# One in-projection pass for all eight prompt tiles, and sample routing spread over the first gathers

### Which function is being tuned?

```python
h = _rmsnorm(x, norm_mix)
z = h @ w_in                            # 1024 -> 2816 columns
x = x + _merge(retention(z), gate(z), sliding_window_attention(z), w_out)

def _peer_tokens(h, w_q, keys, u_tab, v_tab):     # x = x + _peer(_rmsnorm(x), ...)
    q = (h @ w_q).reshape(T, 8, 2, 128)
    s = einsum('tpsd,psnd->tpsn', q, keys)
    s1, i1 = top_k(s[:, :, 0], 16); s2, i2 = top_k(s[:, :, 1], 16)
    cand = s1[..., :, None] + s2[..., None, :]    # 256 sums a head
    sc, sel = top_k(cand, 16)                     # 16 experts a head
    gate = softmax(sc)
    u = u_tab[eidx]                               # 128 experts a token
    act = gelu(einsum('td,tpkd->tpk', h, u))
    return einsum('tpk,tpkd->td', gate * act, v_tab[eidx])
```

### What does the change do?

Tile 1 no longer has a pass of its own through `w_in`: each of the six slices is used for all prompt tiles while it is in place, and ten loads of slices are made where there were fourteen. Of the in-projection of prompt tiles only two groups (tile 1, the two slices left over from the sample) still stand before slot G0, behind the sample's query products. A prompt group is one PSUM bank of eight products (one slice of one tile). The other 46 are laid over slots G0 to G0 + 119. One weight place in the ring moves to its seventh buffer, which no sample choice uses. Tile 1's front moves from slots 4 to 115 after G0 to slots 63 to 125, with its query products one side a slot where they had 2.5. The second half of the sample's routing moves from slots 139 to 162, before the first choice, to G0 + 1 to G0 + 26. VectorE's first 70 additions go to `x`, before 6. The sample's small products of attention and state are issued over several slots.

```diff
-    load=4, rope=(8, 9, 10, 11), rota=12, ... q=51, q_per=2.5, wide=1, cand=(100, 103), ... gate=(115,))
+    load=63, rope=(66, 66, 66, 67), rota=67, ... y=86, y_per=4, x_load=78, x1=90,
+    ms=90, rstd=91, h=91, hT=92, hT_copy=92, q=93, q_per=1, side=(101, 105, 109, 113), cand=(117, 119), sc_per=2,
+    width=(121,), exp_gate=(121,), rank=(122,), pick=(((122, 122, 123), (123, 124, 124)),), gate=(125,),
+    wide=(1,), route_wide=(0,))
...
-    ... q=110, q_per=2, wide=0, cand=(131, 147), sc_per=1, width=(132, 151), ... gate=(135, 162))
+    ... q=110, q_per=2, side=(122, 130, G0 + 1, G0 + 6),
+    cand=(131, G0 + 11), sc_per=1, width=(132, G0 + 17), exp_gate=(140, G0 + 18), rank=(144, G0 + 21),
+    pick=(((133, 133, 133), (134, 134, 134)), ((G0 + 20, G0 + 21, G0 + 22), (G0 + 23, G0 + 24, G0 + 25))),
+    gate=(135, G0 + 26), wide=(0, 1), route_wide=(0, 1))
...
-Z_SLICES = ((0, 1, 4, 5, 2, 3), (2, 3, 0, 1, 4, 5), (4, 5, 0, 1, 2, 3))
-Z_LOADS = ((0, 1, 2, 3, 4, 5), (4, 5, 6, 7, 8, 9), (8, 9, 10, 11, 12, 13))
-W_SLOT = (0, 1, 2, 3, 0, 1, 4, 0, 1, 0, 1, 0, 1, 0)
-Z_PASSES = ((0,), (1,), tuple(range(2, TILES)))
-Z_SLOTS = (((9, 11), (14, 17), (19, 21), (24, 25), (29, 32), (36, 38))
-           + ((143, 144), (145, 146), (147, 148), (149, 150), (151, 152), (153, 154))
-           + tuple((G0 + 2 + 11 * i // 4, G0 + 3 + 11 * i // 4) for i in range(42)))
+W_LOAD = ((0, 0), (1, 1), (4, 2), (5, 3), (2, 0), (3, 1), (0, 0), (5, 4), (1, 1), (4, 0))   # slice, place
+Z_GROUPS = (tuple((i, 0) for i in range(6)) + ((4, 1), (5, 1)) + tuple((i, j) for i in (4, 5) for j in PROMPTS[1:])
+            + tuple((i, j) for i in (6, 7) for j in PROMPTS) + ((8, 1), (9, 1))
+            + tuple((i, j) for i in (8, 9) for j in PROMPTS[1:]))                            # load, tile
+def z_slots():
+    pieces = [(9, 11), (14, 17), (19, 21), (24, 25), (29, 32), (36, 38),
+              (143, 144), (145, 146)]
+    ...
+    for i, j in Z_GROUPS[8:]:
+        wide = 4.4 if i >= 8 and j > 1 else 1.1 if W_LOAD[i][0] == 5 else 2.2
+        at_ = G0 + int(due)
+        pieces.append((at_, at_ + (1 if wide > 2 else 0)))
+        ends.append(pieces[-1][1] + 2)
+        due += wide
...
-IN_X = 6
+IN_X = 70
...
-        w_slots = [..., ring[:, 4096:8192]]
+        w_slots = [..., ring[:, 12288:14336]]
...
-                if n == 2:
-                    eng.wait_ge(z_psum, Z_LAST_OF_LOAD[W_SLOT.index(4)] + 1)
...
-                        eng.wait_ge(z_psum, 12)
+                        eng.wait_ge(z_psum, Z_LAST_OF_FIRST + 1)
```

More of the change, by code:

```diff
@@ L172 @@
     S=31, gn=(33, 34, 35), gstd=35, ret=(38, 39), cat=40, catT=40, catT_copy=42, y=42, y_per=3, x_load=43, x1=50,
-    ms=51, rstd=54, h=54, hT=54, hT_copy=56, q=56, q_per=2, wide=1, cand=(97, 102), sc_per=1, width=(108,), exp_gate=(109,),
-    rank=(113,), pick=(((111, 112, 113), (115, 116, 117)),), gate=(119,))
+    ms=51, rstd=54, h=54, hT=54, hT_copy=56, q=56, q_per=2, side=(68, 76, 84, 92), cand=(97, 102), sc_per=1, width=(108,),
+    exp_gate=(109,), rank=(113,), pick=(((111, 112, 113), (115, 116, 117)),), gate=(119,), wide=(1,), route_wide=(1,))
@@ L176 @@
 AT_FIRST = dict(
[L177 to L181, removed]
@@ L183 @@
-AT_SAMPLE = dict(
[L184 to L189, removed]
+    load=63, rope=(66, 66, 66, 67), rota=67, qkT=67, qaT=68, qkT_copy=(68, 69), sc=69, sw1=70, scT=70, sw0=71, qTd=70,
@@ new lines @@
+    sm=(71, 72, 73, 73), mx=74, exp=74, pT=(75, 75, 76, 76), pT_copy=(77, 77), st=77, o=78, oa=79,
+    S=80, gn=(80, 81, 81), gstd=82, ret=(83, 83), cat=84, catT=85, catT_copy=85, y=86, y_per=4, x_load=78, x1=90,
+    ms=90, rstd=91, h=91, hT=92, hT_copy=92, q=93, q_per=1, side=(101, 105, 109, 113), cand=(117, 119), sc_per=2,
+    width=(121,), exp_gate=(121,), rank=(122,), pick=(((122, 122, 123), (123, 124, 124)),), gate=(125,),
+    wide=(1,), route_wide=(0,))
+AT_SAMPLE = dict(
+    rope=(20, 21, 22, 23), rota=31, qkT=27, qaT=35, qkT_copy=(29, 37), qTd=33, swT=(41, 42, 43, 44), swT_copy=49, sc=48, sw1=51, scT=51,
+    sw0=54, oTr=(57, 58, 59, 60), oTr_copy=62, sm=(54, 55, 57, 58), mx=60, exp=61, pT=(63, 64, 65, 66), pT_copy=(68, 69), o=71,
+    oTa=(73, 74, 75, 76), oTa_copy=78, gn=(75, 76, 77), gstd=79, oa=80, ret=(80, 81), cat=83, catT=87, catT_copy=88, y=90, y_per=3,
+    x_load=66, x1=102, ms=103, rstd=105, h=106, hT=107, hT_copy=108, q=110, q_per=2, side=(122, 130, G0 + 1, G0 + 6),
+    cand=(131, G0 + 11), sc_per=1, width=(132, G0 + 17), exp_gate=(140, G0 + 18), rank=(144, G0 + 21),
+    pick=(((133, 133, 133), (134, 134, 134)), ((G0 + 20, G0 + 21, G0 + 22), (G0 + 23, G0 + 24, G0 + 25))),
+    gate=(135, G0 + 26), wide=(0, 1), route_wide=(0, 1))
@@ L203, in at @@
     return (due if i is None else due[i]) + (slot_of(j - 1) if j else 0)
-Z_SLICES = ((0, 1, 4, 5, 2, 3), (2, 3, 0, 1, 4, 5), (4, 5, 0, 1, 2, 3))
-Z_LOADS = ((0, 1, 2, 3, 4, 5), (4, 5, 6, 7, 8, 9), (8, 9, 10, 11, 12, 13))
-W_SLOT = (0, 1, 2, 3, 0, 1, 4, 0, 1, 0, 1, 0, 1, 0)
-W_LOADS = len(W_SLOT)
-Z_PASSES = ((0,), (1,), tuple(range(2, TILES)))
-Z_GROUPS = tuple((p, n, j) for p in range(3) for n in Z_SLICES[p] for j in Z_PASSES[p])
-Z_FIRST = 6
-Z_SLOTS = (((9, 11), (14, 17), (19, 21), (24, 25), (29, 32), (36, 38))
-           + ((143, 144), (145, 146), (147, 148), (149, 150), (151, 152), (153, 154))
-           + tuple((G0 + 2 + 11 * i // 4, G0 + 3 + 11 * i // 4) for i in range(42)))
@@ L218 @@
[L218 to L224, removed]
+W_LOAD = ((0, 0), (1, 1), (4, 2), (5, 3), (2, 0), (3, 1), (0, 0), (5, 4), (1, 1), (4, 0))
+W_SLOT = tuple(home for _, home in W_LOAD)
+W_LOADS = len(W_LOAD)
+PROMPTS = tuple(range(1, TILES))
+Z_GROUPS = (tuple((i, 0) for i in range(6)) + ((4, 1), (5, 1)) + tuple((i, j) for i in (4, 5) for j in PROMPTS[1:])
+            + tuple((i, j) for i in (6, 7) for j in PROMPTS) + ((8, 1), (9, 1))
+            + tuple((i, j) for i in (8, 9) for j in PROMPTS[1:]))
@@ new lines @@
+Z_FIRST = 6
+def z_slots():
+    pieces = [(9, 11), (14, 17), (19, 21), (24, 25), (29, 32), (36, 38),
+              (143, 144), (145, 146)]
+    ends = [p[1] + 3 for p in pieces]
+    due = 0.0
+    for i, j in Z_GROUPS[8:]:
[4 more added lines that the diff above has]
+        due += wide
+    return pieces, ends
+Z_SLOTS, Z_ENDS = z_slots()
@@ L227, in z_slice_of @@
+Z_END = Z_ENDS[-1] + 2
+assert len(Z_SLOTS) == len(Z_GROUPS) and all(a <= b for a, b in zip(Z_ENDS, Z_ENDS[1:]))
 def z_slice_of(i):
-    return next(n for p in range(3) for n, load in zip(Z_SLICES[p], Z_LOADS[p]) if load == i)
-Z_LAST_OF_LOAD = [max(g for g in range(len(Z_GROUPS)) if z_load_of(g) == i) for i in range(W_LOADS)]
+    return W_LOAD[i][0]
+Z_LAST_OF_LOAD = [max(g for g, (m, _) in enumerate(Z_GROUPS) if m == i) for i in range(W_LOADS)]
+Z_LAST_OF_FIRST = max(g for g, (_, j) in enumerate(Z_GROUPS) if j == 1)
@@ L313, in program @@
         tokens = [pool[:, i * 1024:(i + 1) * 1024].rearrange("p (k t) -> p k t", k=KC) for i in range(TILES - 2)]
-        w_slots = [pool[:, 7168:11264], pool[:, 11264:15360], ring[:, 8192:12288], ring[:, 0:4096], ring[:, 4096:8192]]
+        w_slots = [pool[:, 7168:11264], pool[:, 11264:15360], ring[:, 8192:12288], ring[:, 0:4096], ring[:, 12288:14336]]
         q_slots = [pool[:, 15360:16384]] + [ring[:, i:i + 1024] for i in (12288, 13312, 9216, 10240)]
@@ L536, in wait_z_stored @@
                 last = [(g - Z_FIRST) // 2 + 1 for g in range(Z_FIRST, len(Z_GROUPS))
-                        if Z_GROUPS[g][2] == j and (g - Z_FIRST) % 2 == b]
+                        if Z_GROUPS[g][1] == j and (g - Z_FIRST) % 2 == b]
                 if last:
@@ L633, in slices @@
                     if W_SLOT[i] == 4:
-                        yield 86
-                        eng.wait_ge(oTa_psum, 1)
+                        yield 146
+                        eng.wait_ge(q_psum, SLICES)
                     else:
-                        yield 0 if i < 4 else Z_SLOTS[Z_LAST_OF_LOAD[W_PRIOR[i]]][1] + 1
+                        yield 0 if i < 4 else Z_SLOTS[Z_LAST_OF_LOAD[W_PRIOR[i]]][-1] + 1
                     if W_PRIOR[i] is not None:
@@ L671, in constants @@
                 eng.dma_start(dr["o_vs"][:, 0:WINDOW - DEC, :], dr["vc"][:, DEC:WINDOW, :]).then_inc(rolled, 16)
-                yield slot_of(0) + 122
+                yield slot_of(1)
                 for b in range(2):
@@ L726, in query_sides @@
                         else:
-                            yield slot_of(0) + 4 if side < 3 else at(1, "q") + int(2.5 * (side - 3)) + 3
+                            free = Z_LAST_OF_LOAD[W_SLOT.index(4)]
+                            yield Z_SLOTS[free][-1] + 1 if side < 3 else at(1, "q") + int(at_table(1)["q_per"] * (side - 3)) + 3
                             if side == 0:
-                                eng.wait_ge(q_psum, SLICES)
+                                eng.wait_ge(z_psum, free + 1)
                             if side >= 3:
@@ L779, in in_projection @@
             def in_projection():
```

(50 more changed lines are left out.)

### What did one profiled run look like?

The page is one execution under the profiler, slowest core; times in us unless marked ns, Lnnn a source line. Parts: engine busy times, 40 slices in busy tenths (PEclk is TensorE's granted clock), DMA queues, the critical chain, the costliest instruction groups (busy, mean ns, idle before and its releaser), DMA issues.

```text
span 3299.4 us, 30018 instructions
## 1 busy us (share of the span) xinstructions
PE 2816.1 (85%) x9006; PEld 1417.0 (43%) x9006; DVE 2262.8 (69%) x5240; ACT 1296.3 (39%) x3805; POOL 1468.6 (45%) x1211
## 2 busy tenths in 40 slices
PE   8988999788978897889788978897889788977887
PEld 6745454344524452445244523452345244522222
DVE  1479778466876687678766876787668766875444
ACT  2123224353345434543454345434543454343333
POOL 5124433244644564446344644564446444643332
PEclk8898999899999999999999999999999999999999
DMA  9389999999999999999999999999999999999998
GB/s 381 122 322 400 379 401 377 370 403 412 421 418 406 415 421 415 402 414 421 416 405 413 421 418 406 415 421 415 407 412 421 418 404 417 421 418 422 422 421 354
DMA packets 189893, 1317.03 MB, mean 399 GB/s; under 512 B 22033, under 2 KB 24721, under 8 KB 38033
## 3 DMA queue, kind: packets, MB, share of 16 engines
q0 software_dynamic: 165888, 1208.03, 89.1%
q1 hardware_dynamic: 16496, 94.52, 7.2%
q10 hardware_dynamic: 7344, 12.55, 1.0%
HBM read 1296.27 MB, written 19.66 MB: 399 GB/s over the span
## 4 chain that ended last, share of the span: by engine, by line
DMA 42%; PE 33%; DVE 10%; ACT 9%; issue 5%; POOL 1%; ACTq 0%; SPq 0%; DVEq 0%; POOLq 0%
DMA ring_sb<-uv,expert_sb 41%; PE psum L1046 17%; PE psum L795 8%; DVE ring_sb L1557 5%; DVE y_sb L1600 3%; PE psum L1019 2%; ACT diag_sb L1210 2%; ACT weight_sb L1204 2%; ACT L1202 1%; ACT weight_sb L1202 1%; ACT front_sb L1115 1%; DMA ring_sb<-w_q 1%; PE psum L976 1%; POOL ring_sb L621 1%; PE psum L893 1%
## 5 line engine op out<-in xcount | busy, mean ns | idle before, releaser
L1046 PE MATMUL psum<-ring_sb,diag_sb 128*128 128x512 f32 x3784 | 1867.6, 627 | 422.3 <-ACT diag_sb L1210 421.4
L621 POOL DMA_INDIRECT ring_sb<-uv,expert_sb x1152 | 1414.1, 1228 | 1767.6 <-PE psum L1046 1335.1
L1557 DVE SCALAR_TENSOR_TENSOR ring_sb<-ring_sb,h_sb 128x1024 f32<-128x1024 f32 x1152 | 1408.7, 1223 | 797.9 <-DMA ring_sb<-uv,expert_sb 786.2
L1046 PEld LDWEIGHTS psum<-ring_sb,diag_sb 128*128 128x128 f32 x3784 | 681.6, 196 | 1402.2 <-ACT diag_sb L1210 818.8
L1202 ACT ACTIVATE weight_sb<-weight_sb 128x1 f32<-128x1 f32 x1152 | 232.8, 202 | 1574.8 <-DVE ring_sb L1557 1565.4
L1210 ACT ACTIVATE diag_sb<-ident_sb,weight_sb 128x128 f32<-128x128 f32 x946 | 379.7, 401 | 72.7 <-PE psum L1046 42.6
L1204 ACT ACTIVATE weight_sb<-weight_sb,gate_sb 128x1 f32<-128x1 f32 x1152 | 339.2, 294 | 37.4
L1600 DVE SCALAR_TENSOR_TENSOR y_sb<-ring_sb,weight_sb,y_sb 128x1024 f32<-128x1024 f32 x191 | 245.0, 1283 | 76.8 <-ACT weight_sb L1204 76.8
L1019 PEld LDWEIGHTS psum<-front_sb,pool_sb 128*128 128x128 f32 x1952 | 248.1, 192 | 87.8 <-issue 85.1
L795 PE MATMUL psum<-pool_sb 128*128 128x512 f32 (+1 forms) x672 | 282.6, 573 | 0.0
L1019 PE MATMUL psum<-front_sb,pool_sb 128*128 128x128 f32 x1952 | 251.2, 275 | 2.2 <-ACT front_sb L1150 2.2
(11 more groups left out here) (195 smaller groups left out, 1625.6 us busy)
## 6 DMA issues: line engine op xcount, KB each, us to landing
pool_sb<-w_in SPq DMA_DIRECT2D x9, 2048.0 KB, 11.0
ring_sb<-uv,expert_sb POOLq DMA_INDIRECT x1152, 12.1
ring_sb<-w_q SPq DMA_DIRECT2D x22, 512.0 KB, 9.9
front_sb<-z SPq DMA_DIRECT2D x8, 1408.0 KB, 10.4
z<-gain_final_sb ACTq DMA_DIRECT2D x40, 256.0 KB, 7.6
pool_sb<-w_q SPq DMA_DIRECT2D x4, 2048.0 KB, 21.9
pool_sb<-w_q SPq DMA_DIRECT2D x10, 512.0 KB, 8.7
x_sb<-x SPq DMA_DIRECT2D x9, 512.0 KB, 8.2
```

Of the source, the lines that this page charges most:

```text
L621: eng.indirect_dma_start(out=uv[SLOT[n]], out_offset=None, in_=dr["uv"], in_offset=bass.IndirectOffsetOnAxis(ap=expert[:, j % 2, k:k + 1], ...
L1046: mm = eng.matmul(bank(b + half), diag[d % DIAGS][:, :], uv[SLOT[n]][:, D + half * BANK:D + (half + 1) * BANK], start=first, stop=last)
L1557: eng.scalar_tensor_tensor(out=u, in0=u, scalar=1.0, in1=h[:, :], op0=ALU.mult, op1=ALU.mult, accum_out=weight[:, k:k + 1]).then_inc(dot_r ...
```

### What were the times without the change?

| | |
|---|---|
| time, median of 3 | 3297.28 us |
| profiled execution, time and span | 3301.16 us, 3299.4 us |
| busy: PE, DVE, ACT, POOL | 2816.1 (85%), 2262.8 (69%), 1296.3 (39%), 1468.6 us (45%) |
| DMA | 1317.03 MB, mean 399 GB/s |
| gathers | 165888 packets, 1208.03 MB, 89.1% of the engines' span |
| chain that ended last | DMA 42%, PE 33%, DVE 10%, ACT 9%, issue 5% |

### What happened to the run time?

Run time stayed within half a per cent, up by 0.47%.

The changed kernel takes 3310.22 us (median of 5 runs, 3308.40 to 3316.65) against 3297.28 us (5 runs, 3291.34 to 3298.87): the ratio is 1.0047, 95% interval 1.0032 to 1.0062. It is slower: 13 us between the medians, 15 us by the ratio. The profiled execution took 3308.59 us, its span is 3306.9 us. It reads and writes 1308.64 MB, 8.4 MB less than before; PE is busy for 2807.9 us, DVE for 2263.9 us, both as before within 0.3%.

A forecast was written before the change was run, and what follows sets the result against it. DMA was taken to bound the kernel from the first prompt tile's gathers on. Before that, 27 us and 15 us saved, limited by VectorE at 590 us, start tile 1 some 35 us sooner: 3264 us, range 3242 to 3292.

The forecast's parts named there:

- The first gathers: Sample's start: all six leave at 176 us, the seventh near 192 us, 27 us sooner.
- VectorE's work in the stretch: Sample's gathers up to tile 1: dots, additions, second routing half and tile 1's front make 367 us, without waits.
- The bytes saved: Stretch before tile 1's start: 6.3 MB of repeated weight loads fewer, 15 us at 414 GB/s.
- tile 1's start: End of the sample's gathers: near 625 us before, some 35 us sooner with the change.
- DMA's floor: From 176 us to tile 1's start: 164 MB to move, giving 572 us.
- The 35 us for the tighter front: Waits estimated for tile 1's front in slots 63 to 125, added to VectorE's work to give 590 us.
- 42 us in all: Before tile 1's start: 27 us and 15 us together, all on the path unless VectorE becomes the limit.
- The named risk: Tile 1's query products: weight loads starve TensorE, 72 us where 16 slots give 42; 3306 us, chance of slower 0.06.
- The landing time of 15.6 us: Tile 1's query weights: issue to landing of each load through three buffers, used for the 72 us.

### Why was the prediction wrong?

**Main cause.** The change makes tile 1's front wait for a pass over all prompt tiles. Its last two slices come behind 28 groups of other prompt tiles on TensorE, so its z is complete only near 389 us, and the whole front, the query products and the routing stand in the last 245 us before tile 1's first gather, squeezed into slots 63 to 125. With the front reading a z that is there at once, spread over slots 27 to 125, and the rest as in the change, the kernel took 3284.8 us instead of 3310: 26 us less, more than the whole loss of 15. That run also gave each query side two slots instead of one, so it frees the front of the wait for z, of the squeeze and of TensorE's waits for query weights together. Two parts were tried alone: without 13 of the 16 loads of query weights 15 us less, with the two tables loaded early 11 us less. How the 26 us divide beyond that is open.

**What was right.** The first gathers did come sooner (the seventh at 185 us instead of 219; 192 had been forecast), and the lead was 32 us at the 65th. VectorE's work in the stretch was put at 367 us and measured 366 from 165 us on. Behind 700 us DMA share and rate are as before. The bytes saved were as counted.

**The step that failed.** The prediction took tile 1's start as the later of DMA's floor (572 us) and VectorE's work with 35 us of waits (590 us). Its first gather came at 636 us. The 35 us for the tighter front had no row behind it: from 188 us, where that sum begins, VectorE stood idle for 93 us. And TensorE had no term at all, though it was the fullest engine: 413 us busy in the 450 us of the kernel before. An earlier gather takes none of that away. The change moves TensorE's start by 7 us, and TensorE then stands idle for 57 us instead of 37. 23 us of these lie in one piece, from 390 to 413 us, when z has been stored and it and the tables have to be loaded before anything of the front can go on. Loading the tables early gave 11 us back.

**That TensorE's work counts there, and VectorE's less.** With products left out beside the late front (72 us by estimate, 48 us by the profile) the kernel was 27 us faster; with 14 additions moved from TensorE to VectorE it was 12 us faster, with 11 moved the other way 10 us slower (this one with intervals that just overlap). But it is not a plain sum of one engine's work. Four groups put into the idle 23 us changed nothing (1.0038 against 1.0047): the idle time came back in the next 120 us, while the front's steps on ScalarE and VectorE were waited for. In a kernel that keeps two passes, the same products started sooner made it slower (3303.7 against 3292.6 us). What fits all runs is a chain of the front's steps that passes through TensorE's queue, in which products of other tiles stand in between. How much is the chain's own waits and how much TensorE's other work isn't separated.

**The lead itself was worth little.** The prediction counted 27 us for early gathers and 15 us for bytes, 42 us in all, as lying on the path, and took some 35 of them as the gain. With the second half of the routing put back in front of the choices the kernel was only 8 us slower, with intervals that overlap; the routing spread without the single pass came out level with the kernel before (0.9990); and even with the front freed, 10 us were left. Gathers that come sooner reach the next stop sooner.

**The named risk.** The slower way of the prediction, with a chance of 0.06, was query weights that starve TensorE: loads that need 72 us where 16 slots give 42, and with them 3306 us. The time was nearly met, and half of the reason. TensorE waited for query weights in two waits of 6.3 and 4.1 us. Without 13 of the 16 loads it went through tile 1's query products in 66 us instead of 80, and the kernel was 15 us faster, where the risk counted 30. In that stretch DMA was at a share of 0.86, so it is the waits that cost, not the time that 6.8 MB take at full rate. The landing time of 15.6 us in that sum was the median of seven loads into the ring; over all 13 loads of tile 1's last 13 query sides the median was 8.9 us in the kernel before and 8.3 us in the changed one.

The Trainium skill's "Perfetto Trace Analysis" (Optimization Strategies, under Optimizing DMA Performance) says that the goal is to keep the matmul engine as busy as possible without changing what the program means, and where it stands idle, to work on the engines that hold up the critical path. The runs agree with the second half: work put into the idle 23 us gave nothing, early loads of the tables that it waited for gave 11 us.

Not settled: the profiled execution of the changed kernel is 3 us behind at the 145th gather and 7.5 us at the end of the span, and what the 4.5 us in between are is open; the medians differ by 13 us, and executions of one kernel spread by 8 us and more.

### What carries over to other kernels?

Before an earlier start of one queue is counted as a gain, look for the engine that is fullest between there and the next point where all must meet, and ask whether its work starts sooner or gets less; here it was TensorE, 413 us of work in a stretch of 450, and a lead of 32 us was gone at the end of it. Take that end some gathers behind the meeting point: the 129th gather alone showed a loss of 14 us, the 133rd a lead of 8, the 145th a loss of 3. Merging passes saves loads but hands every consumer its data at the end of the pass: price the consumer's whole chain from that point on, in slots and in waits. When a run leaves out loads, its gain can be that of their bytes or of the waits for them: look in which stretch the time went, and whether DMA was full there. Work moved off the engine that is full at that place helped both times it was tried in the changed kernel; the same edit in a kernel with another schedule did harm, so such settings have to be tried again after each move.

### What was not expected of the hardware?

- The landing time of a load of one size varies widely within a stretch. Of the 13 query loads of 512 KB in the kernel before (380 to 500 us, DMA share 1.00) it was 6.0 to 20.8 us, with a median of 8.9; in the changed kernel (500 to 600 us, DMA share 0.85) 3.7 to 13.7 us with a median of 8.3. The median of seven of them, 15.6 us, was no measure of the rest.
- Single executions of one and the same kernel on one chip differed by up to 16 us (3271.96 to 3287.84 us with the front freed), though every instruction and transfer is the same.
